# Fifty small products with unread results on TensorE, at the first heads of an mLSTM and at the border to the last feed-forward stage

## The chip, the cores and the metric

The kernel runs on one core of one Trainium2 chip. The metric is the device time of one execution in microseconds (us); for a version it is the median of its runs. The engines are PE (TensorE: matmuls and transposes; its weight loads are listed apart as PEld), DVE (VectorE), ACT (ScalarE), POOL (GpSimd) and SP (SyncE, which only starts transfers). They run side by side, each in its own order, and wait for one another on semaphores.

## The reference, cut to what matters

A sequence of 256 tokens of width 1024 goes through eight stages in f32: feed-forward, gated linear attention, feed-forward, feed-forward, differential attention, feed-forward, then a second block with a mixer of window attention and an mLSTM (a "matrix memory", four heads, forward and backward) and a last feed-forward stage. The change touches the mixer and the border behind it:

```python
att_x = window_attention(qx_att, kx_att, avx..., kc_att, vc_att, attn_sink[layer])
h_ml_x, _, _ = mlstm_bidir(xq, xk, xv, xg, st_f, st_b)
ml_x = mlstm_output(h_ml_x, mox, g_mlstm_out[layer])
mix_x = jnp.concatenate([att_x, ml_x], axis=-1) @ w_out[layer]
x = x + gt_m * rms_norm_2(mix_x, g_post_mix[layer])
fx = swiglu(modulate(rms_norm_2(x, g_pre_ffn[layer]), sh_f, sc_f), w_ffn_in[layer], w_ffn_out[layer])
x = x + gt_f * rms_norm_2(fx, g_post_ffn[layer])
```

## The kernel before, in words

All tokens stay on chip as two tiles (t = 0, 1) of 128 rows. The weights stream in as units of 128 x 2048 numbers through a ring of three buffers; ACT rounds each unit to a high part (`w_hi`) and DVE makes the rest (`w_lo`), and every large product is made of three f32r matmuls: high by high, high by low, low by high. The order of the work on each engine is written out by hand; semaphores tie the engines together.

In the mixer (`mix_tensor`, L2211) PE goes through eight attention heads and then the four mLSTM heads. An mLSTM head h has these steps. `broadcast(h, t)` (L2291, L2293) brings a row of decays to all 128 partitions for both directions, by a 40-row and a 128-row matmul each; ACT turns them into weights by exponentials, and a broadcast waits until ACT has read the bank that it overwrites. `ml_scores(h)` (L2305) multiplies queries by keys, 64 rows. DVE weighs and combines both directions (L2121 to L2139). `ml_turn(h)` (L2316) transposes the combined weights, eight transposes, ACT copies them, and `ml_values(h)` (L2328) multiplies them by the values. Between the first heads stand the eight transposes of the attention output (L2397; DVE writes that output at L2101, ACT and DVE then split the transposes into high and low parts) and `output_gate(0)`, a unit of 48 products (L172 to L174).

At the border to the last feed-forward stage PE finishes the output product of the mixer (`last_rows`, L222), then waits for the norm of the first 128 tokens, made by ACT, POOL and DVE. It turns that tile (`norm_turn`, L368, eight transposes); ACT and DVE split it into high and low parts, pair of column blocks by pair; `first_columns` (L553) starts the next products as pairs come: 4 and 4 and 4 on the gate side, 12 on the up side, then the turn of the second tile and the rest.

`keep_warm` (L356) issues products of the identity with itself into a bank that nothing reads. It is called at three earlier places, twice with 20 products and once with 12.

Of the kernel before, what the change touches and what calls it, by code (L numbers as in the profile page):

```python
# [58 lines left out]
def build_blocks(nc, A, C, out, stages=ALL_STAGES, scratch=None):  # L59
# [9 lines left out]
    def n_stage_units(name):  # L69
        return stage_units(name)  # L70

    ctx = ExitStack()
    with ctx:
# [5 lines left out]
        def sem(name):  # L79
            if name not in sems:  # L80
                sems[name] = ctx.enter_context(nc.semaphore(name))
            return sems[name]
# [83 lines left out]
        def next_stage(name):  # L166
            k = index[name] + 1
            return stages[k] if k < len(stages) else None
# [34 lines left out]
        def row_quarter(pe, u, left, t, half, first, last):  # L203

            hi, lo = as_rows(w_hi, u), as_rows(w_lo, u)
            c, r = slice(half * 512, half * 512 + 512), slice(t * P, (t + 1) * P)
            for k in range(2):
                a = left(k)
                for n, (x, w) in enumerate(((a[0], hi), (a[0], lo), (a[1], hi))):
                    mm = pe.matmul(acc[:, t, c], x[:, r], w[:, k, c], start=first and k + n == 0,  # L210
                                   stop=last and k + n == 3)
            return mm
# [9 lines left out]
        def last_rows(pe, name, left, ready):  # L222

            u = base[name] + n_stage_units(name) - 2
            following = next_stage(name)
            ready(0)
            pe.wait_ge(sem("unit_split"), u + 1)
            for half in range(2):
                row_quarter(pe, u, left(0), 0, half, False, False)
            ready(1)  # L230
            pe.wait_ge(sem("unit_split"), u + 2)
            for half in range(2):
                row_quarter(pe, u + 1, left(1), 0, half, False, True).then_inc(sem("quarter_summed"), 1)
            row_quarter(pe, u, left(0), 1, 0, False, False)
            row_quarter(pe, u, left(0), 1, 1, False, False).then_inc(sem("unit_used"), 1)
            row_quarter(pe, u + 1, left(1), 1, 0, False, True).then_inc(sem("quarter_summed"), 1)
            if following and name not in POST_STAGES:
                norm_turn(pe, following, 0)
            row_quarter(pe, u + 1, left(1), 1, 1, False, True).then_inc(sem("unit_used"), 1)
            if following and name in POST_STAGES:  # L240
                norm_turn(pe, following, 0)

        def norm_gain(name):
            i, j = {"ffn0": (0, 0), "gla": (0, 1), "ffn1": (0, 2), "ffn2": (1, 0), "diff": (1, 1),
                    "ffn3": (1, 2)}[name]
            at = COL_NORM + (i * 3 + j) * KT
            return lambda k: cols[:, at + k:at + k + 1]
# [9 lines left out]
        def norm_place(t, k):  # L257

            first = (bank[2], bank[3], acc_bank[0], acc_bank[1])[k // 2]
            second = (acc_bank[2], acc_bank[3], acc_bank[0], acc_bank[1])[k // 2]  # L260
            return (second if t else first)[:, (k % 2) * P:(k % 2 + 1) * P]
# [94 lines left out]
        def keep_warm(pe, count, n=1):  # L356

            for _ in range(count):
                pe.matmul(bank[n][:, 2 * P:3 * P], ident[:, :], ident[:, :], start=True, stop=True)

        def norm_turn(pe, name, t):

            h0 = stage_norm(name)[2]
            pe.wait_ge(sem("norm_scaled"), 2 * stage_norm(name)[1] + t + 1)
            for k in range(KT):
                if t and k in (4, 6):
                    pe.wait_ge(sem("h_ready"), h0 + k + 2)
                pe.transpose(norm_place(t, k), xn[:, t, k * P:(k + 1) * P], ident[:, :]).then_inc(sem("norm_turned"), 1)  # L368
# [1280 lines left out]
        def copied(what):  # L1649
            return MIX_COPIES.index(what) + 1  # L1650
# [560 lines left out]
        def mix_tensor(pe, name):  # L2211
# [54 lines left out]
            def att_values(h):  # L2266
                pe.wait_ge(sem("att_pt0_ready"), h + 1)
                pe.wait_ge(sem("att_pt1_ready"), h + 1)
                if h == 0:
                    pe.wait_ge(sem("mix_copied"), copied("fcol"))  # L2270
                if h == 4:
                    pe.wait_ge(sem("att_out"), TT)
                g = att_head(h) // ATG
                for t in range(TT):
                    at = (h % 4) * TT * AHD + t * AHD
                    for k in range(4):
                        last = pe.matmul(bank[2][:, at:at + AHD], att_pt[:, h % 2, t, k * P:(k + 1) * P],  # L2277
                                         att_kv[:, k, P + g * AHD:P + (g + 1) * AHD], start=k == 0, stop=k == 3)
                last.then_inc(sem("att_pv"), 1)

            def broadcast(h, t):

                for d in range(2):
                    if (h, t) == (0, 0):
                        pe.wait_ge(sem("att_maxed"), 2 * (AH - 2) + d + 1)
                        pe.wait_ge(sem("ml_rows_ready"), 5)
                        pe.wait_ge(sem("ml_masks"), 2)
                    else:
                        pe.wait_ge(sem("ml_exps"), 4 * h + 2 * t + d - 1)
                    r = slice(64 * d, 64 * d + 40)  # L2290
                    pe.matmul(acc_bank[d], ml_pick[r, h:h + 1].broadcast_to([40, P]), ml_rows[r, :], start=True,  # L2291
                              stop=False)
                    pe.matmul(acc_bank[d][:, ml_masked[d][t]], ml_ident, ml_blocks[:, ml_mask[d][t]], start=False,  # L2293
                              stop=True).then_inc(sem("ml_bcast"), 1)

            def ml_scores(h):
                r = slice((h % 2) * MDK, (h % 2 + 1) * MDK)
                if h == 0:
                    pe.wait_ge(sem("ml_qk_ready"), 2)
                for t in range(TT):  # L2300
                    if h == 0:
                        pe.wait_ge(sem("att_maxed"), 2 * (AH - 1) + t + 1)
                    else:
                        pe.wait_ge(sem("ml_weighted"), 4 * (h - 1) + 2 * t + 2)
                    pe.matmul(acc_bank[2 + t], ml_q[r, h // 2, t * P:(t + 1) * P], ml_k[r, h // 2, :], start=True,  # L2305
                              stop=True).then_inc(sem("ml_scores"), 1)

            def ml_turn(h):
                pe.wait_ge(sem("ml_combined"), 2 * h + 2)
                if h >= 1:  # L2310
                    pe.wait_ge(sem("ml_pt_ready"), 2 * h)
                else:
                    pe.wait_ge(sem("h_ready"), h_out + 4)
                for t in range(TT):
                    for k in range(4):
                        last = pe.transpose(bank[t][:, k * P:(k + 1) * P], ml_w[h % 3][:, 0, t, k * P:(k + 1) * P],  # L2316
                                            ident[:, :])
                last.then_inc(sem("ml_c_transposed"), 1)
# [13 lines left out]
            def output_gate(n):  # L2332
                pe.wait_ge(sem("mix_copied"), copied("mo0" if n else "mv3"))
                natural_columns(pe, u + MIX_MO + n, two(bank[3]), S).then_inc(sem("unit_used"), 1)
# [37 lines left out]
            for h in range(AH):  # L2372
# [16 lines left out]
                    value_tile(h + 1)  # L2389
                att_values(h)  # L2390
            broadcast(0, 1)
            pe.wait_ge(sem("att_out"), 2 * TT)
            for b in range(2):
                for kk in range(2):
                    for t in range(TT):
                        c = (2 * b + kk) * P
                        last = pe.transpose(bank[b][:, kk * S + t * P:kk * S + (t + 1) * P], mix_out[:, t, c:c + P],  # L2397
                                            ident[:, :])
                last.then_inc(sem("mixer_transposed"), 1)
            broadcast(1, 0)  # L2400
            ml_scores(1)
            broadcast(1, 1)
            broadcast(2, 0)
            ml_turn(0)
            output_gate(0)
            ml_scores(2)
# [151 lines left out]
        def stage_norm(name):  # L2558

            n, h0 = norms_before(name), h_ready_before(name)  # L2560
            if name == "mix":
                n, h0 = n + 1, h0 + KT
            if name in MODULATED:
                return name, n, h0, S, None, ada_col[:, MODULATED[name]]
            return name, n, h0, S, norm_gain(name), None
# [244 lines left out]
```

## Time and profile before

| | us |
|---|---|
| median of 3 runs | 1424.06 (1423.88, 1424.06, 1425.56) |
| profiled execution, its own time | 1425.26 |
| span of the profiled execution, first to last instruction | 1423.5 |
| PE busy | 1376.1 |
| DVE busy | 968.3 |
| ACT busy | 727.3 |

The span is what the trace covers; the execution's own time has 1.76 us around it. Times in the trace are us from the span's start. The matmul ends are modelled, so PE's busy time can cover short waits; the weight loads show them better. The mixer's first heads are at 1159 to 1177, the border at 1224 to 1242. PEclk is the clock granted to TensorE: 1.00 is 2.4 GHz, 0.50 is 1.2 GHz; over the whole span it is 0.988.

### The profile page before, as it was taken

Reading aid. Unit: us, or ns where it says so; the run is one execution under the profiler, and the core shown is the slowest. Engines: PE = TensorE matmul, PEld = TensorE weight load, DVE = VectorE, ACT = ScalarE, POOL = GpSimd, SP = SyncE. Lnnn points to the kernel's source line nnn. Section 1 sums busy time; section 2 is a strip of 40 time slices with the busy share of each in tenths; the row PEclk is TensorE's granted clock in tenths of the full one; section 3 lists DMA queues with packets and bytes.
Section 4 is the critical chain, followed back from the end, with each engine's and each line's share of the span. In section 5 each row is a group of like instructions: output and inputs, shape, how many; then the busy total and the mean of one; then the engine's idle time right before and its main releaser. Section 6 shows DMA issues by size and latency. Waiting matters only on the chain.

```text
span 1423.5 us, 19500 instructions
## 1 busy us (share of the span) xinstructions
PE 1376.1 (97%) x8044; PEld 1203.6 (85%) x8044; DVE 968.3 (68%) x1107; ACT 727.3 (51%) x978; POOL 114.6 (8%) x173
## 2 busy tenths in 40 slices
PE   6999989999999999999999899999999999899998
PEld 5888879888888888888889778888888878788887
DVE  5788876865777677777776767566577655765555
ACT  5444537454544546444465656544455355554443
POOL 1200000101000000000023012000013002100000
PEclk9999999999999999999999999999999989999999
DMA  8877643442876656888655326565543102265551
GB/s 268 277 262 243 205 131 125 142 161 76 294 263 241 224 185 221 279 261 271 188 175 183 118 89 224 185 200 170 171 148 119 60 1 89 67 238 199 180 203 62
DMA packets 171927, 256.18 MB, mean 180 GB/s; under 512 B 4851, under 2 KB 145438, under 8 KB 168638
## 3 DMA queue, kind: packets, MB, share of 16 engines
q1 hardware_dynamic: 169472, 248.62, 52.0%
q0 software_dynamic: 2176, 6.24, 1.6%
q8 instruction: 64, 1.05, 0.3%
q14 instruction: 25, 0.20, 0.0%
q10 hardware_dynamic: 190, 0.06, 0.0%
HBM read 253.59 MB, written 1.32 MB: 179 GB/s over the span
## 4 chain that ended last, share of the span: by engine, by line
PE 45%; DVE 3%; ACT 2%; issue 1%; POOL 0%; DVEq 0%; POOLq 0%; ACTq 0%
PE acc L210 11%; PE banks L589 10%; PE banks L599 5%; PE banks L172 3%; PE banks L174 3%; PE banks L173 3%; PE banks L553 1%; PE banks L2277 1%; ACT w_hi L157 1%; PE acc L2251 1%; DVE w_lo L163 1%; PE banks L2328 1%; PE banks L1376 1%; PE banks L579 1%; PE acc L1352 1%
## 5 line engine op out<-in xcount | busy, mean ns | idle before, releaser
L163 DVE TENSOR_TENSOR w_lo<-w_raw,w_hi 128x2048 fp32r<-128x2048 f32 x212 | 486.7, 2298 | 140.3 <-ACT w_hi L157 139.6
L157 ACT ACTIVATE w_hi<-w_raw 128x2048 fp32r<-128x2048 f32 x212 | 404.7, 1909 | 67.5 <-PE banks L174 34.5
L589 PE MATMUL banks<-h_both,w_hi 128*128 128x512 f32 x1520 | 371.2, 391 | 1.3 <-issue 1.3
L589 PEld LDWEIGHTS banks<-h_both,w_hi 128*128 128x128 f32 x1520 | 278.6, 188 | 55.6 <-issue 3.0
L599 PEld LDWEIGHTS banks<-h_both,w_lo 128*128 128x128 f32 x1520 | 194.9, 191 | 7.4
L599 PE MATMUL banks<-h_both,w_lo 128*128 128x256 f32 x1520 | 197.2, 283 | 0.0
L210 PE MATMUL acc<-w_hi,act_hi 128*128 128x512 f32 x400 | 156.9, 392 | 0.0
L210 PE MATMUL acc<-w_lo,act_hi 128*128 128x512 f32 x400 | 156.9, 392 | 0.0
L210 PE MATMUL acc<-w_hi,act_lo 128*128 128x512 f32 x400 | 156.8, 392 | 0.0
L172 PE MATMUL banks<-w_hi,h_both 128*128 128x256 f32 (+1 forms) x392 | 121.7, 310 | 0.8 <-DVE h_both L293 0.4
L173 PE MATMUL banks<-w_lo,h_both 128*128 128x256 f32 (+1 forms) x392 | 118.4, 302 | 0.0
L174 PE MATMUL banks<-w_hi,h_both 128*128 128x256 f32 (+1 forms) x392 | 118.4, 302 | 0.0
L453 ACT ACTIVATE silu_gate<-banks 128x512 f32<-128x512 f32 x55 | 32.9, 598 | 151.1 <-PE banks L589 133.3
L469 ACT ACTIVATE act_hi<-act 128x512 fp32r<-128x512 f32 x50 | 31.5, 631 | 138.5 <-PE acc L210 138.5
L210 PE MATMUL acc<-w_hi,h_both 128*128 128x512 f32 x272 | 89.5, 396 | 1.2 <-DVE h_both L868 1.2
L210 PEld LDWEIGHTS acc<-w_lo,act_hi 128*128 128x128 f32 x400 | 75.7, 189 | 16.2
L210 PEld LDWEIGHTS acc<-w_hi,act_hi 128*128 128x128 f32 x400 | 75.7, 189 | 16.0
L210 PEld LDWEIGHTS acc<-w_hi,act_lo 128*128 128x128 f32 x400 | 75.6, 189 | 15.9
L172 PEld LDWEIGHTS banks<-w_hi,h_both 128*128 128x128 f32 x392 | 75.6, 193 | 7.8 <-issue 3.9
L464 ACT ACTIVATE act<-banks 128x512 f32<-128x512 f32 x50 | 29.9, 598 | 100.3 <-PE banks L589 100.3
L511 DVE TENSOR_TENSOR act_lo<-act,act_hi 128x512 fp32r<-128x512 f32 x50 | 34.6, 691 | 63.8 <-ACT act_hi L469 63.7
L174 PEld LDWEIGHTS banks<-w_hi,h_both 128*128 128x128 f32 x392 | 75.5, 193 | 2.6
(331 smaller groups left out, 1820.7 us busy)
## 6 DMA issues: line engine op xcount, KB each, us to landing
w_raw<-in_ffn_w_gu SPq DMA_DIRECT2D x88, 1024.0 KB, 5.1
w_raw<-in_ffn_w_down SPq DMA_DIRECT2D x44, 1024.0 KB, 4.9
arena<-in_w_ada SPq DMA_DIRECT2D x24, 1024.0 KB, 5.5
w_raw<-in_w_ffn_in SPq DMA_DIRECT2D x22, 1024.0 KB, 5.0
w_raw<-in_gla_w_in SPq DMA_DIRECT2D x12, 1024.0 KB, 5.2
w_raw<-in_diff_w_in SPq DMA_DIRECT2D x12, 1024.0 KB, 5.1
w_raw<-in_w_ffn_out SPq DMA_DIRECT2D x11, 1024.0 KB, 4.9
w_raw<-in_w_in SPq DMA_DIRECT2D x9, 1024.0 KB, 5.0
```

Of the source, the lines that this page charges most:

```text
L157: eng.activation(w_hi[:, slot, :], w_raw[:, slot, :], ACT.Copy).then_inc(sem("unit_hi"), 1)
L163: eng.tensor_tensor(w_lo[:, slot, :], w_raw[:, slot, :], w_hi[:, slot, :].bitcast(F32), ALU.subtract).then_inc(sem("unit_split"), 1)
L172: pe.matmul(out_, a[0], b[0], start=first, stop=False)
L173: pe.matmul(out_, a[0], b[1], start=False, stop=False)
L174: return pe.matmul(out_, a[1], b[0], start=False, stop=last)
L210: mm = pe.matmul(acc[:, t, c], x[:, r], w[:, k, c], start=first and k + n == 0, stop=last and k + n == 3)
L453: eng.activation(silu_tiles, summands(GATE)[1], ACT.Copy).then_inc(sem("gate_low"), 1)
L464: eng.activation(act_tiles, summands(UP)[1], ACT.Copy).then_inc(sem("up_low"), 1)
L469: eng.activation(act_pair(name, i)[0], act_tiles, ACT.Copy).then_inc(sem("act_hi_ready"), 1)
L511: eng.tensor_tensor(lo, act_tiles, hi.bitcast(F32), ALU.subtract).then_inc(sem("act_lo_ready"), 1)
L589: return pe.matmul(outs[ct], hi[:, k, ct * P:(ct + 1) * P], h_both[:, k, :, t], start=k == 0, stop=k == KT - 1)
L599: pe.matmul(o[:, 0, :], lo[:, k, ct * P:(ct + 1) * P], h_hi[:, k, t], start=False, stop=False)
```

## The change

Small products are added at six places, 50 in all: 20 behind the first turn of the border to the last feed-forward stage, and 10, 8, 4, 4 and 4 among the first heads of the mLSTM, into the bank that the mixer's value products used before. A wait until ACT has copied that bank (`mv3`) is added ahead of the 10. Nothing is removed or moved.

```diff
@@ last_rows
             row_quarter(pe, u + 1, left(1), 1, 1, False, True).then_inc(sem("unit_used"), 1)
             if following and name in POST_STAGES:
                 norm_turn(pe, following, 0)
+                keep_warm(pe, 20)
@@ mix_tensor
             broadcast(0, 1)
+            pe.wait_ge(sem("mix_copied"), copied("mv3"))
+            keep_warm(pe, 10, 3)
             pe.wait_ge(sem("att_out"), 2 * TT)
...
                 last.then_inc(sem("mixer_transposed"), 1)
+            keep_warm(pe, 8, 3)
             broadcast(1, 0)
             ml_scores(1)
+            keep_warm(pe, 4, 3)
             broadcast(1, 1)
+            keep_warm(pe, 4, 3)
             broadcast(2, 0)
+            keep_warm(pe, 4, 3)
             ml_turn(0)
             output_gate(0)
```

PE's order at the first heads before, from the last part of `broadcast(0, 1)` over the transposes of the attention output to those of head 0:

```order
L2293 MATMUL acc<-act_hi 128x256
L2397 MATMUL banks<-ident,arena 128x128 x8
L2291 MATMUL acc<-act_lo,ml_pick 128x512
L2293 MATMUL acc<-act_hi 128x256
L2291 MATMUL acc<-act_lo,ml_pick 128x512
L2293 MATMUL acc<-act_hi 128x128
L2305 MATMUL acc<-arena 128x512 x2
```

The same place now, where all lines are one to three later (L360 is `keep_warm`):

```order
L2294 MATMUL acc<-act_hi 128x256
L360 MATMUL banks<-ident 128x128 x10
L2400 MATMUL banks<-ident,arena 128x128 x8
L360 MATMUL banks<-ident 128x128 x8
L2292 MATMUL acc<-act_lo,ml_pick 128x512
L2294 MATMUL acc<-act_hi 128x256
L2292 MATMUL acc<-act_lo,ml_pick 128x512
L2294 MATMUL acc<-act_hi 128x128
L2306 MATMUL acc<-arena 128x512 x2
L360 MATMUL banks<-ident 128x128 x4
```

The old instructions keep their order; products stand ahead of and behind the transposes and behind the scores, and in the same way behind the next two broadcasts.

PE's order at the border now, from the end of the mixer's output product to the first products of the last stage (L554 was L553; before, the row of L360 is missing and the others are the same):

```order
L210 MATMUL acc<-w_hi,h_both 128x512
L369 MATMUL banks<-ident,arena 128x128 x4
L369 MATMUL acc<-ident,arena 128x128 x4
L360 MATMUL banks<-ident 128x128 x20
L554 MATMUL banks<-h_both,w_hi 128x2x128 x24
L369 MATMUL acc<-ident,arena 128x128 x8
```

The 20 products come between the turn of the first tile and the products that use it.

## Rows read from the trace of the kernel before

**Rows 1.** Chain that ended last: share of the span by engine.
```profile
PE 45%; DVE 3%; ACT 2%; issue 1%; POOL 0%; DVEq 0%; POOLq 0%; ACTq 0%
```

**Rows 2.** Line 359, keep_warm: count, duration ns min/median/max, first and last start.
```profile
L359 PE MATMUL banks<-ident x104: 270/275/275, 212.6 to 831.2; 128*128 128x128 f32 x104
```

**Rows 3.** Timeline of PEld at an earlier keep_warm: start us, us, engine, line.
```profile
212.34 4.66 PEld L359 LDWEIGHTS banks<-ident 128*128 128x128 f32 x40
216.92 0.91 PEld L368 LDWEIGHTS acc<-ident,arena 128*128 128x128 f32 x8
```

**Rows 4.** Timeline of PE at the mLSTM heads.
```profile
1160.57 1.04 PE L2397 MATMUL banks<-ident,arena 128*128 128x128 f32 x8
...
1167.91 1.93 PE L2316 MATMUL banks<-ident,arena 128*128 128x128 f32 x8
1169.49 0.56 PE L172 MATMUL banks<-w_hi,h_both 128*128 128x256 f32 x1
...
1177.02 1.98 PE L2305 MATMUL acc<-arena 64*128 64x512 f32 x4
...
1180.07 1.04 PE L2316 MATMUL banks<-ident,arena 128*128 128x128 f32 x8
1180.94 1.95 PE L2328 MATMUL banks<-arena 128*128 128x128 f32 x16
...
1187.24 3.36 PE L2328 MATMUL banks<-arena 128*128 128x128 f32 x16
...
1191.22 0.36 PE L172 MATMUL banks<-w_hi,h_both 128*128 128x256 f32 x1
...
1197.07 1.95 PE L2328 MATMUL banks<-arena 128*128 128x128 f32 x16
```

**Rows 5.** Timeline of PEld at the first heads, idle time before in brackets.
```profile
1161.53 0.18 PEld L2291 LDWEIGHTS acc<-act_lo,ml_pick 40*128 40x128 f32 x1 [0.17 <-ACT arena L1850]
...
1165.96 0.18 PEld L2291 LDWEIGHTS acc<-act_lo,ml_pick 40*128 40x128 f32 x1 [0.23 <-ACT arena L1850]
...
1166.92 0.28 PEld L2291 LDWEIGHTS acc<-act_lo,ml_pick 40*128 40x128 f32 x1 [0.22 <-ACT arena L1850]
```

**Rows 6.** Windows: length, busy us (count) PE, PEld, DVE, ACT, POOL, PEclk, DMA.
```profile
212.00:218.00 6.00, 6.00 (x52) 5.71 (x50) 3.29 (x10) 3.07 (x12) 1.00 (x3) 1.00 0.00 0
1162.00:1166.00 4.00, 3.96 (x13) 1.89 (x12) 3.86 (x11) 2.46 (x5) 0.00 (x0) 1.00 0.00 0
1166.40:1173.00 6.60, 6.60 (x28) 5.93 (x28) 6.43 (x17) 2.49 (x5) 0.00 (x0) 0.50 0.00 1
1187.00:1190.00 3.00, 3.00 (x14) 3.00 (x15) 2.86 (x12) 0.90 (x2) 0.43 (x1) 0.50 0.64 200
1228.00:1234.40 6.40, 5.09 (x21) 4.59 (x21) 5.23 (x12) 2.73 (x8) 1.28 (x3) 0.50 0.00 0
```

**Rows 7.** Timeline of DVE at the first heads.
```profile
1159.41 0.76 DVE L2101 TENSOR_TENSOR arena<-banks,st 128x256 f32<-128x256 f32 x2 [2.91 <-PE banks L2277]
...
1165.24 1.41 DVE L2139 SCALAR_TENSOR_TENSOR arena<-arena,st 128x512 f32<-128x512 f32 x2
```

**Rows 8.** Timeline of PE at the border to the last stage.
```profile
1225.42 0.60 PE L368 MATMUL acc<-ident,arena 128*128 128x128 f32 x4
1228.10 1.19 PE L553 MATMUL banks<-h_both,w_hi 128*128 128x256 f32 x4 [2.08 <-DVE h_both L301]
1230.50 4.62 PE L553 MATMUL banks<-h_both,w_hi 128*128 128x256 f32 x20 [1.21 <-DVE h_both L301]
1234.95 1.04 PE L368 MATMUL acc<-ident,arena 128*128 128x128 f32 x8
```

**Rows 9.** Timeline of PEld at the border.
```profile
1231.67 3.24 PEld L553 LDWEIGHTS banks<-h_both,w_hi 128*128 128x128 f32 x16 [0.24 <-DVE h_both L301]
```

**Rows 10.** Timeline of DVE at the border.
```profile
1232.05 0.75 DVE L282 TENSOR_SCALAR arena<-x_sb,rstd 128x1024 f32<-128x1024 f32 x1 [0.43 <-POOL rstd L277]
...
1233.55 0.43 DVE L301 TENSOR_TENSOR h_both<-arena,h_both 128x256 fp32r<-128x256 f32 x1
```

## The prediction

> **What bounds the kernel now.** I read the chain of waits first: PE has 45% of the span on it, DVE 3%, ACT 2% [rows 1]. So a microsecond added to PE costs one unless PE would have waited there, and the question at both places is how much PE waits. The timelines of PE and of its weight loads (PEld) answer it; modelled matmul ends hide short waits on PE, the idle time in front of a weight load does not. Then the windows give the granted clock, where 0.50 is 1.2 GHz and 1.00 is 2.4 GHz. Last come DVE's rows, which say how long a wait would remain for a faster PE.
>
> **Price of an added product.** keep_warm is called for 20 + 20 + 12 = 52 products before, and the trace has 104 matmuls of its line: each f32 product is two instructions [rows 2]. Forty of them, one call of 20, hold the weight loads from 212.34 to 216.92, 4.58 us or 0.1145 us each, 0.229 us a product, at clock 1.00 [rows 3, 6]. The Trainium skill, page "TensorE: Matmul & The Clock Gate", section "Back-to-back issue gap", gives about 81 ns for a sustained 128-column matmul; by it the 60 instructions of the first heads would cost 4.9 us and the forecast would be 2.0 us lower. The row says 114.5 ns for this very line, and the measurement decides.
>
> **First heads: 10 + 8 + 4 + 4 + 4 = 30 products.** At 2.4 GHz they take 30 x 0.229 = 6.87 us of PE. What hides them? The 10 stand ahead of the wait for the attention output. DVE writes that from 1159.41 for 0.76 us, to 1160.17, and PE starts the transposes behind this wait at 1160.57: it did not wait [rows 4, 7]. The new wait for mv3 is free: ACT copies mv3 ahead of the exponentials that broadcast (0, 1) already waits for. What is queued behind both is all of PE's work, beginning with the transposes that ACT and DVE then split; DVE works without a gap there, but its combine of head 0 ends at 1165.24 + 1.41 = 1166.65, before PE turns it at 1167.91 [rows 4, 7]. Its split copies wait for the transposes, so this end moves by at most their 2.3 us, to 1169.0, and PE comes to the turn at 1167.91 + 6.87 - 0.62 = 1174.2 or, with clock returned before it, little earlier. The waits that PE does have, in front of three broadcasts for ACT's exponentials, are 0.17 + 0.23 + 0.22 = 0.62 us [rows 5]. I let all of that be filled; the lower end is nothing.
>
> What comes back is clock. Between 1162 and 1166 PE is busy 3.96 of 4.00 us at 1.00, nearly all of it 64-row scores and 40-row broadcasts; from 1166.4 to 1173 it has 0.50 [rows 6]. In that fall stand the eight transposes of head 0, 1167.91 to 1169.49, 1.58 us, against 0.87 us for the same ones of head 1 (1180.07 to 1180.94), and the output gate's 48 products, 1169.49 to 1177.02, 7.53 us, against 5.85 us for the second gate (1191.22 to 1197.07) [rows 4]. That is 0.71 + 1.68 = 2.39 us, the most that a clock held here returns on these two; the lower end is nothing, if the clock falls all the same. I take the full return, because the added products fill all 128 rows and stand between every two broadcasts, and because 128-row f32 products of 128 columns are what PE runs while the clock comes back after 1187.24 [rows 4]. No other engine takes over, since the chain is PE's here and DVE keeps its lead. So the first heads cost 6.87 - 0.62 - 2.39 = +3.86 us.
>
> **Border: 20 products behind the first turn.** They take 40 x 0.1145 = 4.58 us. The turn's last four transposes start at 1225.42 at 0.11 us each, so the products run from about 1225.9 to 1230.5. PE's wait there is real: four matmuls at 1228.10 after 2.08 us for DVE, the next at 1230.50 after 1.21 us [rows 8]. The four now start 2.4 us later, at 1230.5; at 2.4 GHz a 256-column product takes 5.85 / 48 = 0.122 us [rows 4], so these and the next four end near 1231.5, before the sixteen that wait for DVE until 1231.67 [rows 9]. The whole block is hidden, with 0.2 us to spare; without that cover each microsecond late costs one. What it may win: from 1228 to 1234.4 the clock is 0.50 [rows 6]. The sixteen hold the loads for 3.24 us, to 1234.9, and PE turns the second half at 1234.95. At full clock they take 16 x 0.122 = 1.95, to 1233.6. The turn's input is there earlier (DVE scales it at 1232.05 + 0.75 = 1232.80) and its last two transposes need the split that ends at 1233.55 + 0.43 = 1233.98 [rows 10], which fits: six transposes end at 1234.3. The turn is 1.25 us earlier, and ACT, DVE and PE behind it follow it. Bounds: no gain if the clock falls anyway, 2.1 us if the turn began at 1232.80. I take 1.25.
>
> **Sum.** +3.86 - 1.25 = +2.61 us. Against the profiled execution's 1425.26 (span 1423.5 and 1.76 around it) that is 1427.87; against the median of 1424.06 it is 1426.67. The profiled execution is 1.2 us slower than the median, near the slowest of three (1423.88, 1424.06, 1425.56). An estimate: part of that is clock falls that land elsewhere from run to run, so a median run has less to get back than these rows show. Between the two I take the middle, **1427.3 us**, 0.23% slower. This kernel's measurement tells about 0.2%, or 2.85 us, from no change: slower begins at 1426.9.
>
> **Rivals.**
> - Not slower, because the second fall goes too. From 1187 to 1190 the clock is 0.50 again [rows 6], and the values of head 1 take 3.36 us where those of head 0 took 1.95 [rows 4]: 1.41 us. Nothing is added there, but everything before it is moved by 3.86 us, and the fall may then not come. For it: the stretch in front mixes full and part rows, like the one in front of head 0's values, which ran in 1.95. Against it: the stretch itself is unchanged. It decides if the sixteen value products take below 2.0 us. Time: 1426.67 - 1.41 = 1425.3, no change. Chance 0.25.
> - The clock falls in the first heads all the same. For it: between the products the same broadcasts and scores remain. Then the 2.39 do not come back, and the last eight products (16 instructions) fall into the slow stretch, where an instruction takes 3.36 / 16 = 0.21 us, some 1.5 us more: 1426.67 + 2.39 + 1.5 = 1430.5. Against it: from the first transposes to head 0's turn PE had 7.3 us of work (1160.57 to 1167.91 [rows 4]), and 6.87 us of full-row products are now spread over it. The Trainium skill, same page, section "Why this matters for your kernels", wants no idle gaps of PE between bursts to keep the clock. Here the clock fell behind 3.96 of 4.00 busy us [rows 6], so an idle gap is not what this trace shows; by that rule alone products put into a busy stretch would alter nothing, which is this rival. Chance 0.15.
> - The clock falls during the border's products, since the turn in front of them begins after a wait. Forty instructions at 0.21 us end at 1225.9 + 8.4 = 1234.3; the 24 behind at 0.20 end at 1239, 4 us late: 1426.67 + 1.25 + 4.2 = 1432. Against it: the block of 40 at 212.34, between product rows and a turn as this one will be, ran at 1.00 [rows 3, 6]. Chance 0.04.
> - Faster: second fall gone, and the products cheaper than their row or hidden by waits that a median run has and this trace has not. It would need 1.3 us more beyond 1425.3: 1423.5 at best. Chance 0.06.
> - That the products are dropped as unread is ruled out by the 104 that ran [rows 2].
>
> **How the numbers follow.** Forecast 0.50, between 1426.0 and 1429.0; some 0.12 of it lies below 1426.9. Slower: 0.38 + 0.15 + 0.04 = 0.57. Same: 0.12 + 0.25 = 0.37. Faster: 0.06. The range reaches from a little below the first rival, 1424.8, to the second, 1430.5; what lies outside is about 0.15.
>
> **What would show it.** In the first heads: 60 new instructions at 0.11 to 0.12 us with no idle before the transposes; head 0's turn about 6 us later than before and in 0.87 us; the gate in 5.9 us; the gate's end 3.9 us later. At the border: 40 instructions without a gap, the four first products right behind them, clock 1.00, and from the first turn's last four transposes to the second half's turn 8.3 us, where it was 1234.95 - 1225.42 = 9.5 us [rows 8]. The forecast is wrong if PE is seen idle before the transposes, if the stretch behind the last four products has clock 0.50, or if the values of head 1 take under 2 us.

## The result and the profile after

The changed kernel takes 1432.39 us, the median of 20 runs (1424.50 to 1434.07); the kernel before, on the same chip, 1423.61 (20 runs, 1422.91 to 1425.93). The ratio is 1.0046 [1.0035, 1.0057]: slower. It is taken from all runs (their means are 1430.62 and 1424.04) and not from the medians, which would give 1.0062. The direction was forecast, the size was not: 1427.3 us was the number, 1430.5 the upper end of the range, and the median lies above both.

A median hides here what the runs do. Thirteen of the 20 lie between 1432.0 and 1434.1 with a mean granted clock of 0.988, seven between 1424.5 and 1428.3 with 0.992 to 0.995; between 1428.4 and 1432.0 there is none. I call them the upper and the lower group. The profiled run, 1434.07 us (span 1432.2), is of the upper one.

PE at the first heads in the changed kernel (start us, us, engine, line, operation, count); L360 is keep_warm, L2292 and L2294 broadcasts, L2306 scores, L2317 a head's turn, L172 the output gate's first product:

```profile
1160.50 0.50 PE L2292 MATMUL acc<-act_lo,ml_pick 40*128 40x512 f32 x1
...
1161.84 2.39 PE L360 MATMUL banks<-ident 128*128 128x128 f32 x20
1164.06 1.04 PE L2400 MATMUL banks<-ident,arena 128*128 128x128 f32 x8
...
1168.24 1.98 PE L2306 MATMUL acc<-arena 64*128 64x512 f32 x4
1170.15 2.08 PE L360 MATMUL banks<-ident 128*128 128x128 f32 x8
1172.16 0.79 PE L2292 MATMUL acc<-act_lo,ml_pick 40*128 40x512 f32 x1
...
1174.39 1.91 PE L360 MATMUL banks<-ident 128*128 128x128 f32 x8
1176.23 0.79 PE L2292 MATMUL acc<-act_lo,ml_pick 40*128 40x512 f32 x1
...
1178.46 2.02 PE L360 MATMUL banks<-ident 128*128 128x128 f32 x8
1180.27 1.91 PE L2317 MATMUL banks<-ident,arena 128*128 128x128 f32 x8
1181.83 0.56 PE L172 MATMUL banks<-w_hi,h_both 128*128 128x256 f32 x1
...
1188.62 1.98 PE L2306 MATMUL acc<-arena 64*128 64x512 f32 x4
...
1198.65 1.95 PE L2329 MATMUL banks<-arena 128*128 128x128 f32 x16
```

Its windows there and, in the last row, at the border (length, then busy us and count of PE, PEld, DVE, ACT and POOL, then the granted clock):

```profile
1167.20:1170.40 3.20, 3.20 (x9) 1.47 (x9) 3.13 (x8) 1.31 (x2) 0.00 (x0) 0.96 0.00 0
1170.60:1183.40 12.80, 12.80 (x47) 10.26 (x47) 6.62 (x14) 2.56 (x5) 0.00 (x0) 0.50 0.08 15
1184.00:1190.00 6.00, 6.00 (x43) 5.15 (x42) 0.22 (x1) 1.67 (x2) 0.00 (x0) 1.00 0.26 107
1236.00:1250.00 14.00, 13.18 (x106) 12.27 (x105) 11.76 (x30) 8.79 (x21) 2.09 (x5) 1.00 0.01 1
```

The clock falls from 2.4 to 1.2 GHz behind the scores of head 1, as it did before [rows 6], and is down through a window of 12.8 us, where it was one of 6.6 us [rows 6]. All three calls of four products (8 instructions each, 1.9 to 2.1 us instead of about 1) and head 0's turn stand in the low stretch; the clock returns only in the output gate. The second fall of before, in the values of head 1, is gone: 1.95 us for these sixteen against 3.36 [rows 4].

PE at the border to the last stage in the changed kernel (the last bracket is the wait ahead of a row, and who ended it):

```profile
1235.43 0.60 PE L369 MATMUL acc<-ident,arena 128*128 128x128 f32 x4
1235.87 4.63 PE L360 MATMUL banks<-ident 128*128 128x128 f32 x40
1240.25 1.20 PE L554 MATMUL banks<-h_both,w_hi 128*128 128x256 f32 x8
1241.68 2.17 PE L554 MATMUL banks<-h_both,w_hi 128*128 128x256 f32 x16 [0.24 <-DVE h_both L302]
1243.70 1.04 PE L369 MATMUL acc<-ident,arena 128*128 128x128 f32 x8
```

Forty instructions without a gap; the first products start right behind them, the sixteen still wait 0.24 us for DVE, and from turn to turn it is 1243.70 - 1235.43 = 8.27 us, where it was 9.53 [rows 8]. The clock is 1.00 (last row of the windows above).

A bookkeeping between the two profiles needs the starts of the same piece on both sides. PE in the kernel before, with the first broadcast of the heads, and, for a later point, the scores of head 1 with a broadcast among them:

```profile
1159.23 0.50 PE L2291 MATMUL acc<-act_lo,ml_pick 40*128 40x512 f32 x1
...
1162.95 0.69 PE L2305 MATMUL acc<-arena 64*128 64x512 f32 x1
1163.18 0.49 PE L2291 MATMUL acc<-act_lo,ml_pick 40*128 40x512 f32 x1
1163.48 1.45 PE L2305 MATMUL acc<-arena 64*128 64x512 f32 x3
1164.86 0.33 PE L2293 MATMUL acc<-act_hi 128*128 128x128 f32 x1
```

From that broadcast to the scores of head 2 it was 1177.02 - 1159.23 = 17.79 us [rows 4] and is 1188.62 - 1160.50 = 28.12: +10.33 us, where 3.86 was forecast. The heads begin 1.27 us later, with nothing changed ahead of them. Low stretches come and go there too from run to run: from 228 to 236 the mean clock was 0.79 before and is 1.00, from 1100 to 1107 it was 1.00 and is 0.76. What the 1.27 us are made of was not followed up. From the scores of head 2 to the border's first turn it is 46.81 instead of 48.40 us: -1.59, the second fall. The border gives -1.26. Behind it +0.06 is left. The sum is 8.81, and 1434.07 - 1425.26 = 8.81.

### The profile page after: what moved, and what is told of

Same layout as the page of the kernel before. It is cut to its first block, busy times and chain, and to the rows that moved or that the text cites. A ratio compares the mean times of both kernels' runs of the same rounds, so it can differ in the third digit from the quotient of the medians.

```text
span 1432.2 us, 19700 instructions
## 1 busy us (share of the span) xinstructions
PE 1387.1 (97%) x8144; PEld 1215.1 (85%) x8144; DVE 968.8 (68%) x1107; ACT 727.5 (51%) x978; POOL 114.8 (8%) x173
## 4 chain that ended last, share of the span: by engine, by line
PE 45%; DVE 3%; ACT 2%; issue 1%; POOL 0%; DVEq 0%; POOLq 0%; ACTq 0%
PE acc L210 11%; PE banks L590 10%; PE banks L600 5%; PE banks L172 3%; PE banks L173 3%; PE banks L174 3%; PE banks L2278 1%; PE banks L554 1%; PE banks L360 1%; ACT w_hi L157 1%; DVE w_lo L163 1%; PE acc L2252 1%; PE banks L1377 1%; PE banks L2380 1%; PE banks L580 1%
## 5 line engine op out<-in xcount | busy, mean ns | idle before, releaser
L172 PE MATMUL banks<-w_hi,h_both 128*128 128x256 f32 (+1 forms) x392 | 121.7, 311 | 0.8 <-DVE h_both L294 0.4
L172 PEld LDWEIGHTS banks<-w_hi,h_both 128*128 128x128 f32 x392 | 75.7, 193 | 7.3 <-issue 3.5
L173 PEld LDWEIGHTS banks<-w_lo,h_both 128*128 128x128 f32 x392 | 75.7, 193 | 2.3
```

What stands on the lines that cost most here:

```text
L172: pe.matmul(out_, a[0], b[0], start=first, stop=False)
L173: pe.matmul(out_, a[0], b[1], start=False, stop=False)
```

## The experiments

All times are medians in us; the ratio, of all runs and not of the medians, is to the kernel before, run on the same chip in the same series, whose median stands beside it. "Border" means that the border's 20 products are in.

| kernel | median | range (runs) | before | ratio [95%] |
|---|---|---|---|---|
| border only | 1421.92 | 1421.3-1422.8 (11) | 1423.48 | 0.9986 [0.9978, 0.9995] |
| heads' 30 only | 1431.61 | 1425.5-1429.0 (6), 1434.2-1434.6 (6) | 1423.48 | 1.0048 [1.0032, 1.0065] |
| 10 + 8 | 1427.28 | 1423.8-1425.9 (6), 1428.7-1431.5 (6) | 1423.48 | 1.0024 [1.0011, 1.0038] |
| 4 + 4 + 4 | 1424.34 | 1422.9-1425.5 (11) | 1423.48 | 1.0005 [0.9996, 1.0013] |
| half gate moved, border | 1419.38 | 1417.7-1420.6 (6) | 1423.61 | 0.9968 [0.9956, 0.9979] |
| both gates split, border | 1420.52 | 1417.8-1422.0 (7) | 1423.61 | 0.9973 [0.9963, 0.9984] |
| 512-column products, border | 1426.67 | 1424.2-1428.0 (11) | 1423.61 | 1.0018 [1.0009, 1.0027] |
| 10 + 4 + 4 + 4 | 1426.76 | 1423.7-1428.4 (10) | 1423.61 | 1.0022 [1.0013, 1.0032] |
| 10 + 8 + 4, border | 1428.11 | 1424.0-1429.9 (6) | 1424.07 | 1.0027 [1.0015, 1.0038] |
| half gate moved alone | 1421.24 | 1419.2-1421.7 (11) | 1424.07 | 0.9978 [0.9969, 0.9987] |
| 8 + 4 + 4 + 4 | 1423.40 | 1422.6-1426.7 (11) | 1423.95 | 1.0002 [0.9993, 1.0010] |
| 18 early + 4 + 4 + 4 | 1428.24 | 1427.3-1428.2 (4), 1434.3-1435.0 (3) | 1423.95 | 1.0045 [1.0027, 1.0063] |

**The border alone.**

```diff
             if following and name in POST_STAGES:
                 norm_turn(pe, following, 0)
+                keep_warm(pe, 20)
```

> Only the 20 products at the border, none at the first heads. My theory: the border gains 1.2 us by itself (second half's turn 8.3 us after the first turn's last four transposes instead of 9.5 us, clock 1.00 behind them), and the whole loss is the first heads', so about 1422.4 us. Rival: the border gives back its gain later or costs, since its products shift what follows; then 1423.6 us or more, and the turn may still be 8.3 us.

Measured: 1421.92 against 1423.48, -1.56 us. PE and the window at its border:

```profile
1224.15 0.60 PE L369 MATMUL acc<-ident,arena 128*128 128x128 f32 x4
1224.58 4.63 PE L360 MATMUL banks<-ident 128*128 128x128 f32 x40
...
1232.42 1.04 PE L369 MATMUL acc<-ident,arena 128*128 128x128 f32 x8
```

```profile
1166.60:1172.60 6.00, 6.00 (x23) 4.89 (x23) 5.83 (x17) 2.48 (x5) 0.00 (x0) 0.50 0.01 1
1224.50:1233.00 8.50, 8.26 (x73) 8.06 (x72) 7.36 (x17) 4.47 (x15) 2.08 (x5) 1.00 0.00 0
```

Turn to turn 8.27 us with clock 1.00 at the border, and the fall in the first heads where it was. The border's half of the change is a gain by itself, so the loss must be in the heads. The profiles of all versions agree on the border: in all six that have the border's products the mean clock from 1222 to 1240 is 1.00, in the eight that have not (the kernel before among them) it is 0.81.

**The heads alone.**

```diff
             broadcast(0, 1)
+            pe.wait_ge(sem("mix_copied"), copied("mv3"))
+            keep_warm(pe, 10, 3)
...
+            keep_warm(pe, 8, 3)
             broadcast(1, 0)
             ml_scores(1)
+            keep_warm(pe, 4, 3)
             broadcast(1, 1)
+            keep_warm(pe, 4, 3)
             broadcast(2, 0)
+            keep_warm(pe, 4, 3)
             ml_turn(0)
```

> Only the 30 products at the first heads, none at the border. My theory: the loss of the changed kernel plus the border's 1.2 us, a median near 1433.6 us in two groups of runs, about 1426 to 1429.5 where the clock does not fall in the first heads and 1433 to 1435 where it does. Rival: the first heads cost only the 3.9 us forecast and the border the rest, a median near 1427.5 us in one group.

Measured: two groups as in the changed kernel, with mean clocks 0.990 to 0.994 and 0.987. With six runs in each, the median of 1431.61 lies between the groups and is the time of no run. The profiled run is of the lower group (1425.81 us), so it shows the same code without the fall. PE and a window of it:

```profile
1156.77 0.50 PE L2291 MATMUL acc<-act_lo,ml_pick 40*128 40x512 f32 x1
...
1164.52 1.98 PE L2305 MATMUL acc<-arena 64*128 64x512 f32 x4
1166.43 1.16 PE L359 MATMUL banks<-ident 128*128 128x128 f32 x8
1167.51 0.50 PE L2291 MATMUL acc<-act_lo,ml_pick 40*128 40x512 f32 x1
1167.94 0.33 PE L2293 MATMUL acc<-act_hi 128*128 128x128 f32 x1
...
1168.85 1.05 PE L359 MATMUL banks<-ident 128*128 128x128 f32 x8
1169.83 0.50 PE L2291 MATMUL acc<-act_lo,ml_pick 40*128 40x512 f32 x1
...
1171.16 1.10 PE L359 MATMUL banks<-ident 128*128 128x128 f32 x8
1172.10 1.04 PE L2316 MATMUL banks<-ident,arena 128*128 128x128 f32 x8
1172.89 0.36 PE L172 MATMUL banks<-w_hi,h_both 128*128 128x256 f32 x1
...
1178.82 1.98 PE L2305 MATMUL acc<-arena 64*128 64x512 f32 x4
```

```profile
1163.00:1173.00 10.00, 10.00 (x51) 6.57 (x50) 7.68 (x23) 2.69 (x4) 0.00 (x0) 1.00 0.01 2
```

From the first broadcast to the scores of head 2 it is 22.05 us: +4.26 against the kernel before, with the forecast's +3.86. So where the clock holds, the sum of the forecast is right to 0.4 us. Against the changed kernel's profile, piece by piece: the three fours 3.00 against 5.66 us (each from its start to the start of what follows), the two pairs of broadcasts between them 2.67 against 4.46, the turn 0.79 against 1.56, the gate 5.93 against 6.79. The differences are 2.66 + 1.79 + 0.77 + 0.86 = 6.08, and 28.12 - 22.05 = 6.07: that is what the fall in the first heads costs in the changed kernel's profile.

**Ten and eight without the fours.**

```diff
             broadcast(0, 1)
+            pe.wait_ge(sem("mix_copied"), copied("mv3"))
+            keep_warm(pe, 10, 3)
...
+            keep_warm(pe, 8, 3)
             broadcast(1, 0)
```

> Only the 10 and the 8 products around the transposes of the attention output, without the three fours and without the border's. My theory: 18 x 0.229 = 4.1 us of pure cost, the clock falls behind the scores of head 1 as before and returns in the output gate, so about 1427.5 us with a spread like that of the kernel before (3 us). Rival: the shift of the first heads by 4 us alone makes the long fall, then 1431 us or more, in two groups.

Measured: the median is as expected, the spread is not (7.7 us). The rival's two groups are there, but the upper one is lower than it put them, at 1428.7 to 1431.5 with a mean clock of 0.987 to 0.989. Windows of the profiled run (1428.67 us):

```profile
1167.40:1173.40 6.00, 6.00 (x23) 4.82 (x23) 5.61 (x12) 2.41 (x5) 0.00 (x0) 0.50 0.02 4
1188.00:1194.00 6.00, 6.00 (x27) 5.56 (x27) 5.39 (x16) 2.39 (x7) 0.92 (x2) 0.50 0.56 175
```

Both falls of the heads are there, and the first lasts about as long as before (1.00 again from 1174): in this run eighteen products ahead of the scores of head 1 do not hold the clock behind them, and without fours in it the low stretch isn't drawn out. The three runs at 1431.2 to 1431.5 were not profiled.

**The three fours alone.**

```diff
             ml_scores(1)
+            keep_warm(pe, 4, 3)
             broadcast(1, 1)
+            keep_warm(pe, 4, 3)
             broadcast(2, 0)
+            keep_warm(pe, 4, 3)
             ml_turn(0)
```

> Only the three fours behind the scores of head 1 and the two broadcasts, without the 18 and without the border's. My theory: these stand in the slow stretch, where they take double (24 instructions at 0.23 instead of 0.115 us, 5.5 us) and put off the dense output gate that brings the clock back, so that with the slower broadcasts beside them the runs with a fall come to 1430 us or more, those without one to 1424 to 1426. Rival: they hold the clock, 2.75 us of products against 2.4 us returned, 1424 us in one group.

Measured: one group, no difference to be seen. The theory falls, since no run comes near 1430 us, and its rival stands: with twelve products the clock holds in the profiled run. That run is the fastest of the 11, with a mean clock of 0.992; whether it holds in the other ten, which have 0.990 to 0.991, isn't shown. Two windows, of the heads and of the values of head 1:

```profile
1162.00:1169.00 7.00, 7.00 (x43) 5.17 (x42) 6.79 (x19) 1.37 (x2) 0.00 (x0) 1.00 0.01 1
...
1184.80:1187.60 2.80, 2.80 (x13) 2.69 (x13) 2.70 (x11) 0.87 (x2) 0.41 (x1) 0.50 0.61 185
```

From the first broadcast (1156.79) to the scores of head 2 (1174.81) it is 18.02 us against 17.79: the products cost what the clock gives back, and the second fall stays.

**The half gate.** Instead of adding products, the first half of the output gate that the kernel computes anyway (24 of its 48 products, one tile of 128 tokens) is moved to where the first four stood.

```diff
+            def half_gate(n, t):
+                pe.wait_ge(sem("mix_copied"), copied("mo0" if n else "mv3"))
+                last = natural_columns(pe, u + MIX_MO + n, [two(bank[3])[t]], S + t * P)
+                if t:
+                    last.then_inc(sem("unit_used"), 1)
...
             ml_scores(1)
+            half_gate(0, 0)
             broadcast(1, 1)
             broadcast(2, 0)
             ml_turn(0)
-            output_gate(0)
+            half_gate(0, 1)
```

It was run with the border's 20 products.

> The border's 20 products as in the change, none of the 30 at the first heads; instead the first half of output gate 0 (24 needed products, 2.9 us at 2.4 GHz) is moved up behind the scores of head 1, where the change has its first four. My theory: work that is needed anyway fills that place as well as added products and costs nothing, so the border's gain (1421.9 us) plus up to 2.4 us: 1419.5 to 1421 us, clock 1.00 from 1160 to 1177 in the profile. Rival: with half a gate less behind it, the stretch after head 0's turn loses the clock instead, or DVE gets head 1 too late; then 1421.9 us or more.

Measured: 1419.38 against 1423.61, ratio 0.9968 [0.9956, 0.9979], better than both kernels. PE (lines as in the changed kernel; L172 the first product of either half of the gate) and two windows:

```profile
1158.35 0.50 PE L2292 MATMUL acc<-act_lo,ml_pick 40*128 40x512 f32 x1
...
1162.07 1.98 PE L2306 MATMUL acc<-arena 64*128 64x512 f32 x4
1163.98 0.39 PE L172 MATMUL banks<-w_hi,h_both 128*128 128x256 f32 x1
...
1173.76 1.98 PE L2306 MATMUL acc<-arena 64*128 64x512 f32 x4
```

```profile
1158.00:1174.00 16.00, 15.96 (x89) 11.61 (x89) 13.52 (x35) 7.36 (x13) 0.00 (x0) 1.00 0.00 1
1215.00:1240.00 25.00, 23.68 (x174) 21.50 (x172) 19.82 (x36) 15.05 (x32) 4.12 (x11) 1.00 0.20 62
```

No low stretch in either place, and 15.41 us from the first broadcast to the scores of head 2, where it was 17.79: in this run the clock comes back and nothing is paid for it.

**Both gates split.** The same for the second gate, behind the scores of head 3.

```diff
+            half_gate(1, 0)
...
-            output_gate(1)
+            half_gate(1, 1)
```

> As the half gate, and the first half of output gate 1 moved up behind the scores of head 3 too. My theory: the second fall (the values of head 1 in 3.4 instead of 1.95 us) goes too where it came, some 0.5 to 1 us in the median below the half gate's, 1419 to 1420.5 us. Rival: the second fall came in too few runs to show, or the copy of gate 0's result that the moved half waits for comes late: the half gate's time or above it.

Measured: 1420.52; its interval overlaps that of the half gate alone with the border. No gain to show, which was the rival. In the profile of the half gate with the border the clock is 1.00 from 1174 to 1200 too, so that run had no second fall left to take away.

**Products of 512 columns.** The changed kernel, each of the 30 products replaced by one fp32r matmul of 512 columns, which takes about the same time.

```diff
+            def dense(count):
+                for _ in range(count):
+                    pe.matmul(bank[3], ml_ident, ml_blocks, start=True, stop=True)
...
-            keep_warm(pe, 10, 3)
+            dense(10)
```

(and so for 8, 4, 4 and 4)

> The change as it is, but each of the 30 products of the first heads is one f32r matmul of 512 columns (0.227 us at 2.4 GHz by the rows of the output rows) in place of two f32 matmuls of 128 columns (0.229 us). My theory: the loss comes from where the products stand and how long they take, not from their kind: two groups of runs again, near 1425 and 1432 us. Rival: products that keep the array streaming hold the clock in every run: one group near 1424.7 us, the fast group of the change.

Measured: one group of 11 runs, mean clock at least 0.992 in each. PE and a window:

```profile
1160.86 2.46 PE L2394 MATMUL banks<-act_hi 128*128 128x512 f32 x10
```

```profile
1160.00:1182.00 22.00, 22.00 (x115) 16.25 (x115) 14.49 (x35) 7.45 (x13) 0.00 (x0) 1.00 0.10 35
```

The theory, two groups again, falls; the rival's one group stands, 2 us above the time that it gave. The ten take 2.30 us (1160.86 to 1163.16) where they took 2.22, and the scores of head 1 come as late after the first broadcast (7.86 us against 7.74), yet no run has the upper group's time: what the products are matters beside how long they take. The edit changes the number of columns, the number format, the instructions per product and the operands at once; which of these it is isn't shown. Against the kernel before of its own series the median is +3.06 us, where the forecast's sum for a clock that holds was +2.61; that 1426.67 is also that sum set on 1424.06 is chance.

**Ten and the fours.**

```diff
             broadcast(0, 1)
+            pe.wait_ge(sem("mix_copied"), copied("mv3"))
+            keep_warm(pe, 10, 3)
...
             ml_scores(1)
+            keep_warm(pe, 4, 3)
...
+            keep_warm(pe, 4, 3)
...
+            keep_warm(pe, 4, 3)
```

> The 10 and the three fours at the first heads, without the 8 and without the border's 20. The fours alone gave 1424.3 us in one group, all 30 gave two groups, 1425.5 to 1429 and 1434.2 to 1434.6. My theory: what decides is how much later the scores of head 1 come, so with 10 (2.3 us later in place of 4.1) the median is the fours' plus 2.3 us, 1426.6 us, if no run has the long slow stretch, and two groups with the upper one near 1432.5 us if some have it. Rival: it takes the 8 right ahead of the broadcasts; then one group at 1426.6 us or below.

Measured: 1426.76, and no upper group in 10 runs. The profiled run has clock 1.00 from 1160 to 1175 and a fall at 1189 to 1193. By these runs the eight ahead of broadcast (1, 0) are needed for the upper group, or it is their time; the last two kernels below were to tell which.

**One four instead of three.** The changed kernel without the second and third four.

```diff
             broadcast(1, 1)
-            keep_warm(pe, 4, 3)
             broadcast(2, 0)
-            keep_warm(pe, 4, 3)
             ml_turn(0)
```

> The change without its second and third four: the 10, the 8, the first four behind the scores of head 1, and the border's 20. My theory: where the clock falls behind those scores, each later four stands in the slow stretch, takes 1.8 to 2.1 us there and puts off the output gate; without the two the upper group of runs comes down from 1432 to 1434 us by 4 us or more, to 1430 us or below, while the runs without a fall are 1.8 us below the change's, near 1423 us. Rival: the long slow stretch comes from the 22 products ahead of it; then the upper group stays near 1432 us less at most 1.8 us.

Measured: 1424.0 to 1429.9; the upper end is 4.2 us below the changed kernel's. The profiled run, 1429.88, has the fall. PE and its window:

```profile
1159.82 0.50 PE L2292 MATMUL acc<-act_lo,ml_pick 40*128 40x512 f32 x1
...
1169.48 2.07 PE L360 MATMUL banks<-ident 128*128 128x128 f32 x8
...
1184.49 1.98 PE L2306 MATMUL acc<-arena 64*128 64x512 f32 x4
```

```profile
1169.50:1179.50 10.00, 10.00 (x33) 7.46 (x33) 5.99 (x16) 2.84 (x5) 0.00 (x0) 0.50 0.01 2
```

The low stretch fills a window of 10 us instead of 12.8, and from the first broadcast to the scores of head 2 it is 24.67 us instead of 28.12, 3.45 us less for eight products that cost 1.83 at full clock: the fours stand in the low stretch at double price and keep the dense gate, in which the clock comes back, away. The upper end is as expected, though only 0.3 us below what the rival allows (1432 less 1.8). The lower end is not: 1424.0 and 1426.4, where 1423 was expected.

**The half gate without any product.** The edit of the half gate alone.

```diff
             ml_scores(1)
+            half_gate(0, 0)
...
-            output_gate(0)
+            half_gate(0, 1)
```

> The half gate behind the scores of head 1 alone, without any added product. My theory: the two gains are apart, so the half gate with the border's products (1419.4 us) plus the border's 1.6 us: near 1421 us, 2.5 us below the kernel before. Rival: the border's products gain only or more behind the moved half, since they meet the clock elsewhere: 1419.9 us or below, or 1422.5 us or above.

Measured: 1421.24 against 1424.07, -2.83 us, ratio 0.9978 [0.9969, 0.9987]. With the border's -1.56 that makes -4.4, and both together gave -4.23: within the spread of the runs the two add.

**Eight and the fours.**

```diff
+            pe.wait_ge(sem("mix_copied"), copied("mv3"))
+            keep_warm(pe, 8, 3)
             broadcast(1, 0)
             ml_scores(1)
+            keep_warm(pe, 4, 3)
...
+            keep_warm(pe, 4, 3)
...
+            keep_warm(pe, 4, 3)
```

> The 8 behind the transposes of the attention output and the three fours, without the 10 and without the border's 20. The ten and the fours had one group of runs to 1428.4 us; all 30 had an upper group at 1434. Theory one: the upper group comes with how much later the scores of head 1 stand (1.8 us here, 2.3 with the ten, 4.1 with both): then one group here, the fours' 1424.3 plus 1.8, near 1426 us. Theory two: it comes with the 8 right ahead of broadcast (1, 0): then two groups, the upper one near 1432 us.

Measured: 1423.40, no upper group. The theory that the eight right ahead of the broadcasts bring it falls. The other, by delay, fits the groups, though the time is 2.6 us below what it gave.

**Eighteen in one block, early.**

```diff
+            pe.wait_ge(sem("mix_copied"), copied("mv3"))
+            keep_warm(pe, 18, 3)
             broadcast(0, 1)
...
             ml_scores(1)
+            keep_warm(pe, 4, 3)
...
+            keep_warm(pe, 4, 3)
...
+            keep_warm(pe, 4, 3)
```

> The three fours in their places and the other 18 products in one block ahead of broadcast (0, 1), none around the transposes and none at the border, so that the scores of head 1 stand as late as with all 30. Theory one (how late the scores stand): two groups as with all 30, near 1426 and 1434 us. Theory two (the 8 right ahead of the broadcasts): one group, the fours' 1424.3 plus 4.1, 1426 to 1429 us.

Measured: two groups, four runs at 1427.3 to 1428.2 (mean clock 0.991) and three at 1434.3 to 1435.0 (0.987). So the group near 1434 does not need the products in their two blocks around the transposes; among the kernels with 128-column products it comes where 18 of them (18 x 0.229 = 4.1 us) stand ahead of the scores of head 1 and all three fours behind, and not with 8, with 10 or with none. The profiled run, 1427.41, is of the lower group, with clock 1.00 from 1158 to 1200.

## Why the prediction was right in direction and wrong in size

- **Price of a product: held.** The ten take 2.22 us (1161.84 to 1164.06), the forty instructions of the border 4.38 (1235.87 to 1240.25): 0.22 us a product, against 0.229 taken. The fours, with the change to and from them, take 1.08, 0.98 and 0.94 us in the heads-only profile, 0.24 to 0.27 a product. The 81 ns for a matmul that the prediction cites from the Trainium skill (page "TensorE: Matmul & The Clock Gate", section "Back-to-back issue gap") would make, as an estimate, 3.2 us of these forty; the 4.38 us do not agree with it.
- **What hides the products, and the waits: held.** In the heads-only profile no weight load between the first broadcast and the gate waits for ACT any more, so 0.62 us is filled. DVE's combine of head 0 is not late for the turn there: it ends at 1165.86, and the turn starts at 1172.10.
- **A term that was missing.** Before, a broadcast's matmul ran inside the scores of head 1: four scores and that matmul took 1162.95 to 1164.86, 1.91 us. With the first four between them the four scores alone take 1164.52 to 1166.43, 1.91 us as well, and the broadcast's matmul 0.43 us more behind them (1167.51 to 1167.94). 6.87 - 0.62 - 2.39 + 0.43 = 4.29, and 4.26 was measured where the clock held. That this fits to 0.03 is partly luck: piece by piece the products took 7.11 us, and the broadcasts and transposes between them got back 0.89 and not 0.62, since the last broadcasts too had stood in the old low stretch; 7.11 - 0.89 - 2.39 + 0.43 = 4.26. The Trainium skill, page "TensorE: Matmul & The Clock Gate", section "Why this matters for your kernels", says that matmuls on few rows whose operands lie in distinct row groups run concurrently; the scores of head 1 (rows 64 to 127) and the first matmul of the broadcast (rows 0 to 39) agree with it, 0.43 us for nothing.
- **"I take the full return": the step that failed.** It takes the 2.39 us as certain. The heads-only profile shows them come back, the changed kernel's profile shows them not, and 13 of its 20 runs have the time and the mean clock of the second (an estimate: 12.8 us at half clock take 0.0045 from the mean clock of a span of 1432 us; 0.004 to 0.007 lie between the groups). Neither reason given was enough. Full rows between every two broadcasts: eighteen such products ahead of the scores of head 1 leave the fall in its place in the profile of ten and eight, and together with the fours they make runs of both kinds. The kind of product that ran as the clock came back after 1187.24: the fours are of that kind, and with 24 of their instructions in the low stretch the clock stayed at 0.50 until the gate. Two of the three signs of a wrong forecast came, the clock of 0.50 behind the last four products and the values of head 1 in under 2 us. A smaller slip lies in the reading of the stretch ahead of the fall: about 1 of its 3.96 busy us are the broadcasts' 128-row matmuls (L2293), so "nearly all" is three quarters.
- **The rival for that case was undersized.** "The clock falls in the first heads all the same" had 0.15 and 1430.5 us. It put only the last eight products into the low stretch, 1.5 us. All three fours and both pairs of broadcasts between them stood in it: 6.07 us dearer than with the clock held, against the 2.39 + 1.5 = 3.89 of the rival. One four instead of three took the upper end of the runs down by 4.2 us and the profiled heads by 3.45, more than the 1.83 of the eight products, so the fours themselves draw the stretch out. With 6.07 in place of 3.89 the rival's time would be 1426.67 + 6.07 = 1432.7. That 1432.39 is the median is partly luck: this sum leaves out the 0.4 us of the missing term and the 1.59 of the second fall.
- **The border: held.** 1.25 us forecast and 1.26 in the profile; alone it gave -1.56 us, ratio 0.9986 [0.9978, 0.9995]. Even the 0.2 us to spare was there, as 0.24 us of wait.
- **The second fall:** the rival that said it would go (0.25) was right for the profiled run, 1.59 us, but in the company of the first fall's cost. In other profiles it stays (the fours alone, ten and eight), and in the profile of the border only, with the heads as before, it is gone: there the values of head 1 take 1.95 us. So its going can't be put down to either part of the change.

What stays open is why one run falls and the next of the same kernel doesn't. The later scores of head 1 are not enough: with 512-column products they are as late, and none of 11 runs is in the upper group. Nor are the 18 and the fours, since 17 of the 39 runs that have both (the changed kernel, the heads only, eighteen early) are of the lower group. The changed kernel's profile is the only one of a run above 1430 us; its four runs at 1424.5 to 1425.0 were not profiled, and which other low stretches they lack isn't shown. One thing that differs between the profiles, though the code that runs ahead of the heads is the same, is when the heads begin: between 1156.6 and 1160.5. Whether that decides was not tested.

## What to carry to other kernels

Price a filler twice, at both clocks, and with everything that stands between it and the work in which the clock comes back; a filler that does not hold the clock pays double, as the fours did here (1.81 to 2.01 us for 0.94 to 1.08), and keeps it down longer. Fill only a wait that PE really has, as at the border (-1.56 us); where PE is busy already, move dense work that is needed anyway into the thin stretch, as the half gate (-2.83 us, and 1419.38 us with the border's 20). And look at all the runs: one profile and a median told of a kernel here that in 7 of 20 runs was another one.

## What was not expected of the hardware

- PE busy for 12.80 of 12.80 us, no weight load in that stretch waiting for another engine, and a granted clock of 0.50 throughout. The Trainium skill, page "TensorE: Matmul & The Clock Gate", section "Why this matters for your kernels", asks for no idle gaps of PE between bursts to avoid a drop; here there was none and the clock stayed down, so that rule does not cover this stretch.
- With 128-column f32 products 13 of 20 runs have the time and mean clock of the fall; with 512-column fp32r ones in the same places and of about the same time none of 11 (one run of each has a profile).
- Eighteen and 12 small products, 7 us of work, make a kernel with runs within 3.2 us into one whose runs lie up to 9.1 us apart (the heads alone), in groups that the mean clock tells apart: 0.987 against 0.990 to 0.994.
